# The fourth pair of each unit's weighted expert rows summed by VectorE in SBUF instead of by TensorE in PSUM

## What was changed

VectorE takes picks 6 and 7 of each unit. It multiplies their gelus by their gates into `coef`, then adds each v row times its coefficient to `own`, an array of 1024 columns in SBUF, and waits for each addition before the next. It frees these two slots itself. TensorE leaves these picks out, and the diagonals are numbered without them. At the end of each tile TensorE adds `own` to the tile's banks through the identity.

```diff
+VECTOR_BATCHES = (3,)
...
+    m.own = at("own", [P, D], A_PAR + C_MIXW)
+    m.coef = sb("coef", [P, BATCH])
...
+                    elif n >= RING and on_vector(k):
+                        pool.wait_ge(own_free, by_vector(n - RING))
                     elif n >= RING:
-                        pool.wait_ge(row_free, n - RING + 1)
+                        pool.wait_ge(row_free, by_tensor(n - RING))
...
                 for k in slots:
+                    if on_vector(k):
+                        continue
                     n = i * TOPK + k
-                    pe.wait_ge(diag_ready, n + 1)
+                    d = by_tensor(n)
+                    pe.wait_ge(diag_ready, d)
...
                 add_rows(i, range(2 * BATCH, TOPK))
+                if h == PH - 1:
+                    pe.wait_ge(sum_ready, t + 1)
+                    for c in range(2):
+                        last = pe.matmul(y[t % 2][:, c, :], ident, mem.own[:, c * GROUP:(c + 1) * GROUP],
+                                         start=False, stop=False, skip_group_check=True)
+                    last.then_inc(sum_added, 1)
...
-                act.wait_ge(row_free, (t + 1) * PH * TOPK)
+                act.wait_ge(sum_added, t + 1)
...
                 dve.wait_ge(gelu_ready, i * BATCHES + (b + 1))
+                if b in VECTOR_BATCHES:
+                    add_rows(i, b)
+                    return
                 for k in range(b * BATCH, (b + 1) * BATCH):
                     n = i * TOPK + k
-                    if n >= DIAGS:
-                        dve.wait_ge(row_free, n - DIAGS + 1)
+                    d = by_tensor(n)
+                    if d > DIAGS:
+                        dve.wait_ge(row_free, d - DIAGS)
...
+            def add_rows(i, b):
+
+                t, h = divmod(i, PH)
+                cols = slice(b * BATCH, (b + 1) * BATCH)
+                if h == 0 and b == VECTOR_BATCHES[0] and t > 0:
+                    dve.wait_ge(sum_added, t)
+                step(dve.tensor_tensor(mem.coef[:], mem.gelu[:, i % 2, cols], mem.gate[:, i % INDEXES, cols], ALU.mult))
+                for k in range(b * BATCH, (b + 1) * BATCH):
+                    n = i * TOPK + k
+                    v = rows[:, n % RING, D:]
+                    c = mem.coef[:, k % BATCH:k % BATCH + 1]
+                    if h == 0 and k == BATCH * VECTOR_BATCHES[0]:
+                        dve.tensor_scalar(mem.own, v, c, None, ALU.mult).then_inc(own_free, 1)
+                    else:
+                        dve.scalar_tensor_tensor(out=mem.own, in0=v, scalar=c, in1=mem.own, op0=ALU.mult, op1=ALU.add).then_inc(own_free, 1)
+                    dve.wait_ge(own_free, by_vector(n))
+                if h == PH - 1 and b == VECTOR_BATCHES[-1]:
+                    dve.sem_inc(sum_ready, 1)
```

More of the change, by code:

```diff
@@ L380, in build, with on_vector, by_tensor, by_vector @@
         out_stored = sem("out_stored")
+        own_free = sem("own_free")
+        sum_ready = sem("sum_ready")
+        sum_added = sem("sum_added")
         block = ctx.enter_context(nc.Block())
         TAKEN = N_ALL - N_BRANCH
+        def on_vector(k):
+            return k // BATCH in VECTOR_BATCHES
+        def by_tensor(n):
+            return n // TOPK * (TOPK - BATCH * len(VECTOR_BATCHES)) + sum(not on_vector(k) for k in range(n % TOPK + 1))
+        def by_vector(n):
+            return n // TOPK * BATCH * len(VECTOR_BATCHES) + sum(on_vector(k) for k in range(n % TOPK + 1))
         def x2_taken(g, t):
@@ L876, in add_rows @@
                 for k in slots:
+                    if on_vector(k):
+                        continue
                     n = i * TOPK + k
-                    pe.wait_ge(diag_ready, n + 1)
+                    d = by_tensor(n)
+                    pe.wait_ge(diag_ready, d)
                     for c in range(2):
-                        last = pe.matmul(y[i // PH % 2][:, c, :], mem.diag[:, n % DIAGS, :],
+                        last = pe.matmul(y[i // PH % 2][:, c, :], mem.diag[:, (d - 1) % DIAGS, :],
                                          rows[:, n % RING, D + c * GROUP:D + (c + 1) * GROUP],
@@ L1337, in diagonals @@
                 dve.wait_ge(gelu_ready, i * BATCHES + (b + 1))
+                if b in VECTOR_BATCHES:
+                    add_rows(i, b)
+                    return
                 for k in range(b * BATCH, (b + 1) * BATCH):
                     n = i * TOPK + k
-                    if n >= DIAGS:
-                        dve.wait_ge(row_free, n - DIAGS + 1)
-                    dve.tensor_scalar(mem.diag[:, n % DIAGS, :], ident, mem.gelu[:, i % 2, k:k + 1],
+                    d = by_tensor(n)
+                    if d > DIAGS:
+                        dve.wait_ge(row_free, d - DIAGS)
+                    dve.tensor_scalar(mem.diag[:, (d - 1) % DIAGS, :], ident, mem.gelu[:, i % 2, k:k + 1],
                                       mem.gate[:, i % INDEXES, k:k + 1], ALU.mult, ALU.mult).then_inc(diag_ready, 1)
+            def add_rows(i, b):
[15 more added lines that the diff above has]
+                    dve.sem_inc(sum_ready, 1)
             def finish(t):
```

## What the kernel has to compute

```python
def reference(x, ...):                       # x: (1, 1024, 1024) float32
    ...                                      # token mixers; x += merged @ W_out
    x = x + peer_ffn(rmsnorm(x, ffn_norm_w[l]), ...)
    return rmsnorm(x, final_norm_w)

def peer_ffn(x, w_q, keys_1, keys_2, u_tab, v_tab):
    q = (x @ w_q).reshape(B, S, 8, 256)
    s1 = einsum(q[..., :128], keys_1)        # 128 scores per head and half
    s2 = einsum(q[..., 128:], keys_2)
    ...                                      # top 16 of each, top 16 of their 256 sums -> idx
    gate = softmax(top_s)
    # per token and head: 16 experts of 16384
    act = gelu(einsum('thkd,td->thk', u_tab[idx], x)) * gate
    return einsum('thk,thkd->td', act, v_tab[idx])
```

## The kernel as it stood

| | |
|---|---|
| median of the runs | 3425.64 us |
| profiled execution, own time | 3427.39 us |
| its span in the profile | 3425.6 us |
| PE busy | 2820.2 us (82%) |
| DVE busy | 2307.4 us (67%) |
| POOL busy | 1447.3 us (42%) |
| ACT busy | 559.1 us (16%) |
| gathered rows, bytes and DMA share | 1073.81 MB, 75.8% |
| mean granted TensorE clock | 0.949 |

### Its profile

One profiled execution on the slowest core, in us unless ns is written; L12 is line 12 of the kernel. 1 busy time (PEld: TensorE's weight loads), 2 busy tenths in 40 slices (PEclk: granted clock), 3 DMA queues, 4 the chain that ended last, 5 costly groups with the idle time before them and its releaser, 6 DMA issues.

```text
span 3425.6 us, 25247 instructions
## 1 busy us (share of the span) xinstructions
PE 2820.2 (82%) x7958; PEld 1426.0 (42%) x7958; DVE 2307.4 (67%) x5613; ACT 559.1 (16%) x1113; POOL 1447.3 (42%) x1120
## 2 busy tenths in 40 slices
PE   8999999989977797777778887777777777777777
PEld 6777877744433333333333333233233233233322
DVE  1464164466776777666667787777777777777775
ACT  3332332211111111111011111111111111111110
POOL 3334332343454443344334454454444444444442
PEclk9999999999999998888889999999999999999999
DMA  4222413399999999999999999999999999999995
GB/s 156 90 95 88 163 65 112 134 423 421 421 421 420 420 421 384 373 401 378 384 367 412 413 420 420 421 421 421 421 421 421 421 420 421 421 421 420 419 414 245
DMA packets 191958, 1192.77 MB, mean 348 GB/s; under 512 B 20552, under 2 KB 36176, under 8 KB 58576
## 3 DMA queue, kind: packets, MB, share of 16 engines
q0 software_dynamic: 147456, 1073.81, 75.8%
q1 hardware_dynamic: 44368, 117.35, 9.4%
HBM read 1171.14 MB, written 19.93 MB: 348 GB/s over the span
## 4 chain that ended last, share of the span: by engine, by line
DMA 44%; PE 37%; DVE 14%; issue 4%; ACT 1%; POOL 0%; SPq 0%; DVEq 0%; ACTq 0%; POOLq 0%
DMA rows<-in_experts,index 39%; PE banks L880 18%; DMA scores<-key_scores 5%; PE banks L649 5%; PE banks L706 4%; PE banks L707 4%; PE banks L708 4%; DVE rows L1365 3%; DVE diag L1342 1%; DVE ind L1161 1%; DVE ind L1154 1%; DVE rest L1155 1%; DVE val L1158 1%; PE banks L662 1%; DVE val L1151 1%
## 5 line engine op out<-in xcount | busy, mean ns | idle before, releaser
L880 PE MATMUL banks<-rows,diag 128*128 128x512 f32 x4096 | 1945.6, 628 | 560.2 <-DVE diag L1342 560.1
L601 POOL DMA_INDIRECT rows<-in_experts,index x1024 | 1222.5, 1194 | 1483.7 <-PE banks L880 1392.2
L1365 DVE CUSTOM_DVE_ANT_0 rows<-rows,hcur 128x1024 f32<-128x1024 f32 x1024 | 1227.7, 1223 | 472.2 <-DMA rows<-in_experts,index 443.1
L880 PEld LDWEIGHTS banks<-rows,diag 128*128 128x128 f32 x4096 | 790.5, 199 | 1699.0 <-issue 864.1
L1063 ACT ACTIVATE gelu<-dots 128x2 f32<-128x2 f32 x512 | 102.5, 203 | 2200.5 <-DVE dots L1365 2200.5
L582 POOL TENSOR_TENSOR w_low<-stage,w_high 128x1024 fp32r<-128x1024 f32 x92 | 224.6, 2442 | 447.6 <-ACT w_high L939 447.6
L1342 DVE TENSOR_SCALAR diag<-params,gelu,gate 128x128 f32<-128x128 f32 x1024 | 307.0, 343 | 23.7 <-ACT gelu L1063 23.7
L649 PE MATMUL banks<-h2T,wq 128*128 128x512 f32 x512 | 224.0, 592 | 0.0
L706 PE MATMUL banks<-hT_high,w_high 128*128 128x512 f32 x400 | 161.8, 404 | 0.3 <-PE banks L708 0.3
L707 PE MATMUL banks<-hT_low,w_high 128*128 128x512 f32 x400 | 158.4, 396 | 0.0
L708 PE MATMUL banks<-hT_high,w_low 128*128 128x512 f32 x400 | 158.1, 395 | 0.0
(11 more groups left out here) (162 smaller groups left out, 1962.1 us busy)
## 6 DMA issues: line engine op xcount, KB each, us to landing
stage<-in_weights SPq DMA_DIRECT2D x76, 512.0 KB, 3.3
wq<-in_w_query SPq DMA_DIRECT2D x16, 1024.0 KB, 16.7
rows<-in_experts,index POOLq DMA_INDIRECT x1024, 28.7
stage<-in_w_out SPq DMA_DIRECT2D x16, 512.0 KB, 3.7
scores<-key_scores SPq DMA_DIRECT2D x56, 128.0 KB, 7.2
x<-in_x SPq DMA_DIRECT2D x8, 512.0 KB, 7.0
guv<-in_x SPq DMA_DIRECT2D x8, 512.0 KB, 4.2
merged_branches<-guv SPq DMA_DIRECT2D x8, 512.0 KB, 7.2
```

The costliest lines, as they stand in the source:

```text
L601: pool.indirect_dma_start(out=rows[:, s, :], out_offset=None, in_=experts_in, in_offset=bass.IndirectOffsetOnAxis(ap=mem.index[:, i % INDE ...
L880: last = pe.matmul(y[i // PH % 2][:, c, :], mem.diag[:, n % DIAGS, :], rows[:, n % RING, D + c * GROUP:D + (c + 1) * GROUP], start=False, ...
L1365: last = dve.tensor_tensor_reduce(out=u, in0=u, in1=hcur[:, t % 2, :], scale=1.0, scalar=0.0, op0=ALU.mult, op1=ALU.add, accum_out=mem.dot ...
```

## A guess before measuring

Gathers bound most of the expert stage, a loop of queries, match and score wait about 1280 to 1890 us. 3425.6 + 1 (loops) + 1.7 (last tile's tail) = 3428 us, 8 times in 10 between 3414 and 3438.

## On the chip

Change in run time: +0.57%.

The changed kernel took 3445.81 us, the median of five runs (3442.22 to 3446.57). Beside it, on the same chip, the kernel before took 3425.54 us (3425.10 to 3426.16). The ratio is 1.0057, with a 95% interval of 1.0043 to 1.0072: slower by 20 us. The forecast was 3428 us, with a range up to 3438.

The account below looks back on a forecast made before the run.

Parts of the forecast that it names:

- the gathers set the pace in most of the stage: Expert stage, 1890 to 2400 us: DMA moves 420 GB/s, so neither less TensorE work nor some 2 us more VectorE work matters.
- the loops with queries: About 1280 to 1890 us: a loop of about 92 us for two units binds; about 5.5 such loops run.
- VectorE's pair costs 2.3 us more: Fourth pair on VectorE: 2.9 us in place of 0.60, from a coefficient and two passes of 1.14 each plus 0.15 wait.
- row 12's diagonal comes as late as TensorE starts the row in the kernel before: Late in the unit: the diagonal moves from about 1621.2 to 1623.5; TensorE started row 12 near 1623.4.
- So the 3.43 us turn into waiting, with 0.2 us a loop lost, 1 us in all.: Query loops: TensorE's saving of 3.43 us each becomes waiting for VectorE; 0.2 us lost per loop, 1 us in all.
- The sum: Whole kernel: 3425.6 + 1 + 1.7 = 3428 us, from the loops' loss and the last tile's tail.
- the sum's two matmuls: End of the last tile: four passes of 0.43 us lengthen the tail by 1.7 us.
- 3.43 us for each loop, 19 us in all: Query loops: a row costs TensorE 1.72 us, so one pair fewer could take 3.43 us from each, 19 us in all.
- VectorE's extra work entering each loop twice: Rival for the query loops: time near 3450 us; chance given for slower by over 0.2%: 0.17.

## Review

### Why the prediction was wrong

The main cause of the 20 us is that the moved pair made VectorE, and no longer TensorE, the engine that ends last in every second unit of one stretch, and that TensorE's granted clock was cut in the waits that followed. The stretch runs from about 1280 to 1990 us, units 14 to 27. In an odd unit TensorE matches the keys, and VectorE then waits until the scores have come back through memory. In the even unit after it TensorE forms queries, adds the unit's rows (row 12 is pick 12: four passes over its diagonal and its v row) and forms queries again; all of that, and VectorE's diagonals for it, must be done before the next match. VectorE led by only some 2 us there, and the pair costs it 2.3 us more. So TensorE waited 1.19 us ahead of row 10 and 2.28 us ahead of row 12, which used up the 3.43 us that it was spared, and in four of the seven even units its last 16 passes then took 8.67 us instead of 6.97, at a granted clock of 0.80.

That the place is right is shown by two kernels. With the pair on VectorE in even units alone the kernel took 3446.1 us, with it in odd units alone 3430.9, beside 3427.6 for the kernel before on the same chip.

Point by point:

- The prediction said that the gathers set the pace in most of the stage, and that nothing changes there. Right. From 2400 to 2900 us both kernels move 421 GB/s, and the changed kernel's lateness stays between 16.8 and 18.6 us from unit 32 to the end.
- It said that the loss or gain is decided in the loops with queries. Right. All but 1.7 us arose in units 13 to 28. It counted 5.5 such loops; the trace has seven even units with queries on both sides (14 to 26). That miscount alone would have moved its sum by 0.3 us.
- It said that VectorE's pair costs 2.3 us more, and that row 12's diagonal comes as late as TensorE starts the row in the kernel before. Right. The pair took VectorE 0.52 us and now takes 2.83. The single addition was put too low, at 1.14 plus a wait of 0.15: it takes 1.285 us, and the two start 1.32 us apart. The Trainium skill, "VectorE: DVE Perf Modes", section "The TRN2 errata", has (N+151)/0.96 ns for a float32 addition of two arrays; an estimate from it for 1024 columns is 1.22 us, and this case's trace, with a scalar in the operation besides, lies 5% over it. Row 12 starts 21.06 us after the unit's first row; the forecast amounts to 20.9.
- "So the 3.43 us turn into waiting, with 0.2 us a loop lost, 1 us in all." This is the step that failed. It took the waiting itself as free. In an ordinary even unit VectorE's lateness, with the clock at full speed, costs 0.56 us (34.90 us from queries to queries when idle matmuls fill the waits, 34.34 before). Behind waits of 1.19 and 2.28 us the last four rows took 1.7 us more in four of the seven units, three times as much as the lateness. With idle matmuls in the two waits the granted clock was 1.00 over these rows in all seven, and the kernel took 3437.0 us, with a ratio to the kernel before of 1.0028 in place of 1.0057.
- The sum also took every loop to be alike. In the two even units that begin a tile VectorE also finishes the previous tile, with a pass of 1.28 us, and row 12 starts 22.20 us after the unit's first row. In the kernel before, TensorE didn't notice (34.34 us from queries to queries there too); now it is 36.0 us even with the waits filled, 1.7 more than before.
- It said that the sum's two matmuls lengthen the last tile's tail by 1.7 us. Right for the tail: from the last dot product to the end it is 16.0 us before and 17.7 after. But the same four passes of 0.43 us also stand in the chain at the two tile ends that fall into the loops, 3.4 us that the sum left out.
- It named 3.43 us for each loop, 19 us in all, as what could be gained. Too high, even as a bound. With the pair left out on both engines the kernel took 3422.6 us, 5 us less than before: five ordinary even units gain 2.2 us each, the two at a tile's start lose 1.1 each, and the added matmuls still cost their time.
- The measured time lies near the 3450 us that the prediction gave for VectorE's extra work entering each loop twice. That is no success of that rival: with the pair on VectorE in odd units alone the kernel took 3430.9 us, 3.3 more than before, no more than the added matmuls at the tile ends account for. The loss enters once, in the even unit.

For the seven even units from 14 to 26 the timelines of the changed kernel give, over 34.34 us each, 2.26 three times, 0.56 twice, 3.4 and 1.7 at the two tile starts: 13.0 us, of which the lateness makes 6.2 and the slow passes 6.8. With the two tile ends, 3.4, that is 16.4. TensorE's queries start 1.3 us later than before the change in unit 14 and 17.4 us later behind the rows of unit 26, so 16.1 us were lost between. The tail's 1.7 us come on top.

The granted clock was cut in five of these units. In unit 24 the slow passes were rows 10 and 11, and since row 12 would have waited for VectorE anyway, they cost nothing. In the other two (20 and 26) the same waits left the full clock. Why there and not here stays open.

### What to carry to other kernels

Before moving work from one engine to another, compare when both arrive at the points where one waits for the other, in the stretch that binds: a lead of some 2 us was all that VectorE had, and 2.3 us of work used it up. Count the engine's rarer duties (here the end of a tile) against that lead as well. And a wait on TensorE isn't worth only its length: here waits of 1.19 and 2.28 us were followed in most units by 1.7 us of slower passes, and TensorE, spared 3.43 us per unit, needed 2.26 us more for an ordinary one.

### What the runs showed of the hardware

Two waits of 1.19 and 2.28 us, 3.7 us of matmuls apart and after over 30 us of unbroken matmuls, were enough for a cut: the granted clock over the next 8.7 us was 0.80, between the levels of 2.4 and 1.2 GHz. With 0.30 us idle in the same place it was 1.00. The cut isn't certain: in two other units the same two waits were followed by 16 passes in 7.13 us, at a granted clock of 1.00. In the gather-bound stretch from 2400 to 2900 us, where TensorE has fewer passes and waits for diagonals many times in each unit, the mean granted clock went from 0.95 to 0.87 at no cost in time: the gathers moved 421 GB/s as before.
